# State-space heads in pairs, masks on the group scores, decays on ScalarE, dt as the second chunk

### What is the reference?

```python
def ssd_branch(z, xbc, dt_f_raw, dt_b_raw, ...):
    xbc = jax.nn.silu(dwconv_centred(xbc, conv_w, conv_b))
    xs, bm, cm = jnp.split(xbc, ...)          # 16 heads of 64; B and C of 4 groups
    dt = softplus(dt_raw + dt_bias)
    a = -exp(a_log) * dt                      # one for each direction
    y = ssd(xs * dt_f, a_f, bm, cm) + flip(ssd(flip(xs * dt_b), flip(a_b), flip(bm), flip(cm)))
    y = (y + xs * d_skip) * jax.nn.silu(z)
    y = y * rsqrt(mean(y * y, within the group) + eps) * norm_w

def ssd(xdt, a, bm, cm):                      # equal to the chunked form
    cs = cumsum(a)                            # decay from s to t: exp(cs[t] - cs[s]), s <= t
    y[t] = sum over s <= t of (cm[t] . bm[s]) * exp(cs[t] - cs[s]) * xdt[s]
```

### Which lines change?

- The heads are taken in 8 pairs. The products of the two heads of a pair alternate between output partitions 0 to 63 and 64 to 127. A pair is done in every second slot, from chunk 12 to chunk 26, and its rows two chunks earlier.
- The running sums are made four times over on the partitions. High and low parts lie below each other, so that one matmul with a contraction of 64 picks both, and the two heads use different halves of the array's rows.
- The scores of a group are multiplied by a 0/1 mask once, by VectorE as it reads them from PSUM. The mask additions are gone.
- ScalarE reads the broadcast sums from PSUM, takes max(0, column sum - row sum) in four pieces for each head, then one exponential over 768 columns. VectorE multiplies by the scores in one instruction over 768 columns, for all heads. GpSimd has no part in it.
- The dt chunk comes second instead of ninth. Its arithmetic, the sums, the turning of x and the products of x and dt are spread over chunks 2 to 8, the scores come after chunk 9.

```diff
-    out += [("dt", w_in, 0, 8, COL_DT, 128)]
+    out.insert(DT_CHUNK, ("dt", w_in, 0, 8, COL_DT, 128))
...
-HEAD_SLOTS = {14 + i: [i] for i in range(6)} | {20 + i: [6 + 2 * i, 7 + 2 * i] for i in range(5)}
-
-GROUP_END = {17: 0, 20: 1, 22: 2, 24: 3}
-POOL_HEADS = [6, 8, 10, 12, 14]
-DVE_HEADS = [h for h in range(HEADS) if h not in POOL_HEADS]
+DT_CHUNK = 1
+PAIR_SLOTS = [12, 14, 16, 18, 20, 22, 24, 26]
+
+GROUP_END = {PAIR_SLOTS[2 * g + 1]: g for g in range(GROUPS)}
+ROW_SLOTS = [c - 2 for c in PAIR_SLOTS]
...
+                def sums_of_a():
+
+                    a0, a1 = [a_rep[:, t, :, :].rearrange("p r e -> p (r e)") for t in range(TOK)]
+                    o = acc[2]
+                    mm(o[:, 0:256], a0, K("upper", 256), start=True, stop=False)
+                    mm(o[:, 128:256], a1, K("upper"), start=False, stop=True)
+                    mm(o[:, 256:512], a1, K("ones", 256), start=True, stop=False)
+                    mm(o[:, 256:384], a0, K("lower"), start=False, stop=True)
...
+                    mm(o[:, 96:128], K("lower"), a1, start=True, stop=True).then_inc(cs_done, 1)
...
+                def rows(p):
+
+                    if p == 0:
+                        pe.wait_ge(sc_ready, l * 4 + 2)
                     for d in range(2):
-                        e = 16 * d + h
-                        o, pick, t = acc[h % 2][:, d * SEQ:(d + 1) * SEQ], one_hot[:, e:e + 1].to_broadcast([32, P]), slice(d * SEQ, (d + 1) * SEQ)
-                        mm(o, pick, sums_hi[:, t], start=True, stop=False)
-                        last = mm(o, pick, sums_lo[:, t], start=False, stop=True)
+                        t = slice(d * SEQ, (d + 1) * SEQ)
+                        for i in range(2):
+                            e, r = 16 * d + 2 * p + i, slice(64 * i, 64 * i + 64)
+                            last = mm(acc[i][:, t], one_hot[r, e:e + 1].to_broadcast([64, P]), sums[r, t], start=True, stop=True)
                     last.then_inc(rows_ready, 1)
 
-                def head(h):
-
-                    g, b, lo = h // 4, acc[2 + h // 4 % 2], 64 * (h % 2)
-                    if h % 4 == 0 and g >= 2:
+                def heads(p):
+
+                    g = p // 2
+                    if p == 0:
+                        pe.wait_ge(sc_ready, l * 4 + 4)
+                    if p % 2 == 0 and g >= 2:
                         pe.wait_ge(y3_ready, l * 4 + g - 1)
-                    if h in POOL_HEADS:
-                        pe.wait_ge(v_pool, l * len(POOL_HEADS) + POOL_HEADS.index(h) + 1)
-                    else:
-                        pe.wait_ge(v_ready, l * len(DVE_HEADS) + DVE_HEADS.index(h) + 1)
-                    o = b[lo:lo + 64, (h // 2 % 2) * SEQ:(h // 2 % 2 + 1) * SEQ]
-                    e, cols = decay[:, h % 2, :, :], slice(h * 64, h * 64 + 64)
-                    mm(o, xdt[:, 0, 0, cols], e[:, 0, 0:256], start=True, stop=False)
-                    mm(o, xdt[:, 1, 1, cols], e[:, 1, 128:384], start=False, stop=False)
-                    mm(o[:, 0:P], xdt[:, 1, 0, cols], e[:, 0, 256:384], start=False, stop=False)
-                    mm(o[:, P:SEQ], xdt[:, 0, 1, cols], e[:, 1, 0:128], start=False, stop=True).then_inc(y_done, 1)
+                    pe.wait_ge(v_ready, l * 16 + 2 * p + 2)
+                    for d, t, e0, n, t0 in ((0, 0, 0, 256, 0), (1, 1, 512, 256, 0), (1, 0, 256, P, 0), (0, 1, 384, P, P)):
+                        for i in range(2):
+                            h = 2 * p + i
+                            o = acc[2 + g % 2][64 * i:64 * i + 64, p % 2 * SEQ + t0:p % 2 * SEQ + t0 + n]
+                            last = mm(o, xdt[:, d, t, h * 64:h * 64 + 64], decay[:, i, e0:e0 + n], start=e0 == 0, stop=e0 == 384)
+                    last.then_inc(y_done, 1)
...
                 def slot(c):
 
-                    for h in HEAD_SLOTS.get(c, []):
-                        head(h)
-                    for h in HEAD_SLOTS.get(c + 1, []):
-                        rows(h)
+                    if c in PAIR_SLOTS:
+                        heads(PAIR_SLOTS.index(c))
+                    if c in ROW_SLOTS:
+                        rows(ROW_SLOTS.index(c))
...
                         pe.sem_inc(waited, 1)
                         for i in range(2):
@@ -689,35 +707,21 @@
                                 last = nc.tensor.transpose(acc[0][:, k * 32:(k + 1) * 32], dta[:, i, t * P:(t + 1) * P],
                                                            kc[0:32, KC["ident"]:KC["ident"] + 32])
                         last.then_inc(dtT, 1)
-                    if c == 11:
+                    if c == 5:
...
+                        pe.wait_ge(sums_lo_ready, l * 2 + 2)
+                        turn_x(1, 2)
+                    if c == 9:
+                        pe.wait_ge(xdt_ready, l * 8 + 8)
+                        for g in range(GROUPS):
+                            ssd_scores(g)
...
-            with pool.Fori(0, DEPTH) as l:
-                for hd in POOL_HEADS:
-                    pool.wait_ge(exp_ready, l * 16 + hd + 1)
-                    pool.wait_ge(sc_ready, l * 4 + hd // 4 + 1)
-                    decayed(nc.gpsimd.tensor_tensor, hd).then_inc(v_pool, 1)
...
+                def drops(p, i):
+
+                    act.wait_ge(rows_ready, l * 8 + p + 1)
+                    h = 2 * p + i
+                    for e0, r0, n, k in ((0, 0, 256, 0), (256, 256, P, 2), (384, P, P, 1), (512, 256, 256, 3)):
+                        e = h + (16 if k >= 2 else 0)
+                        chain(A(decay[:, i, e0:e0 + n], acc[i][:, r0:r0 + n], ACT.Relu, bias=cs_tok[:, k, e:e + 1], scale=-1.0))
+
+                def heads_exp(p, i):
+
+                    chain.sync()
+                    A(decay[:, i, :], decay[:, i, :], ACT.Exp, scale=-1.0).then_inc(exp_ready, 1)
...
+                def late(c):
+                    if c - 1 in ROW_SLOTS:
+                        heads_exp(ROW_SLOTS.index(c - 1), 1)
...
+                for c in range(9):
                     multiplied(c, cx)
-                    if c == 7:
+                    if c == DT_CHUNK:
+                        act.wait_ge(dt_dve, l * 2 + 1)
+                        A(dts[:, 1, :], dts[:, 1, :], ACT.Exp).then_inc(dt_act, 1)
+                        split_hi(c + 2, cx, cr)
+                        act.wait_ge(dt_dve, l * 2 + 2)
+                        A(dts[:, 3, :], dts[:, 2, :], ACT.Ln).then_inc(dt_act, 1)
+                        continue
+                    q = c - (c > DT_CHUNK)
...
-                def heads_exp(hs):
-                    for h in hs:
-                        act.wait_ge(arg_ready, l * 16 + h + 1)
-                        e = decay[:, h % 2, :, :]
-                        for t, lo, hi, k in ((0, 0, 256, 0), (0, 256, 384, 2), (1, 0, 128, 1), (1, 128, 384, 3)):
-                            col = ncs[:, k, h + (16 if k >= 2 else 0):h + (16 if k >= 2 else 0) + 1]
-                            last = A(e[:, t, lo:hi], e[:, t, lo:hi], ACT.Exp, bias=col)
-                        last.then_inc(exp_ready, 1)
...
+                    late(c)
                     split_hi(c + 2, cx, cr)
...
-                def heads_arg(hs):
-                    for h in hs:
-                        dve.wait_ge(rows_ready, l * 16 + h + 1)
-                        if h >= 2:
-                            dve.wait_ge(y_done, l * 16 + h - 1)
-                        for t in range(2):
-                            last = tt(decay[:, h % 2, t, :], acc[h % 2][:, t * P:t * P + 384], K("mask_ssd", 384), ADD)
-                            if t == 0:
-                                chain(last)
-                        last.then_inc(arg_ready, 1)
-
-                def heads_decayed(hs):
-                    for h in hs:
-                        if h in DVE_HEADS:
-                            dve.wait_ge(exp_ready, l * 16 + h + 1)
-                            if h in (0, 4, 9, 13):
-                                dve.wait_ge(sc_ready, l * 4 + h // 4 + 1)
-                            decayed(tt, h).then_inc(v_ready, 1)
+                x, w, u_, ln = dts[:, 0, :], dts[:, 2, :], dts[:, 1, :], dts[:, 3, :]
+
+                def steps_of_dt():
+
+                    one, den = dts[:, 4, :], dta[:, 0, :]
+                    dve.wait_ge(dt_dve, l * 2 + 2)
+                    chain(ts(one, w, 1.0, None, ALU.is_equal))
+                    yield
...
+                    chain.sync()
+                    ts(dta[:, 1, :], den, pc1[0:32, P1["a_exp"]:P1["a_exp"] + 1], -1.0, MUL, MUL).then_inc(dta_ready, 1)
+
+                def heads_decayed(p, i):
+                    h = 2 * p + i
+                    dve.wait_ge(exp_ready, l * 16 + h + 1)
+                    dve.wait_ge(sc_ready, l * 4 + h // 4 + 1)
+                    tt(decay[:, i, :], decay[:, i, :], scores[:, h // 4, :], MUL).then_inc(v_ready, 1)
+
+                def mask_scores(g):
+                    dve.wait_ge(sc_done, l * 4 + g + 1)
+                    b, m = acc[g][:, :], scores[:, g, :]
```

(186 more changed lines are left out.)

132 lines of the change are left out of this document (40 added, 92 removed).

### What does the profiler show before the change?

One profiled execution on the slowest core, in us unless ns is written; L12 is line 12 of the kernel. 1 busy time (PEld: TensorE's weight loads), 2 busy tenths in 40 slices (PEclk: granted clock), 3 DMA queues, 4 the chain that ended last, 5 costly groups with the idle time before them and its releaser, 6 DMA issues.

```text
span 1850.9 us, 34143 instructions
## 1 busy us (share of the span) xinstructions
PE 1777.4 (96%) x12434; PEld 1621.4 (88%) x12446; DVE 1398.6 (76%) x2381; ACT 903.0 (49%) x1436; POOL 338.5 (18%) x296
## 2 busy tenths in 40 slices
PE   6999999999999999999999999999999989999997
PEld 5998879998998888999898888799979988979996
DVE  5768867777777868777789978866678997786667
ACT  5645455555654545555634554443344355443442
POOL 0001100000000200000089931000006995100000
PEclk9999999999999999999999999999999999999999
DMA  6543345555454345555454344555545444355552
GB/s 208 164 144 114 115 146 196 176 187 182 140 169 137 93 153 165 187 198 176 157 168 160 123 152 135 182 194 183 183 138 181 160 133 141 106 200 187 192 190 91
DMA packets 230972, 296.43 MB, mean 160 GB/s; under 512 B 5155, under 2 KB 198333, under 8 KB 230845
## 3 DMA queue, kind: packets, MB, share of 16 engines
q1 hardware_dynamic: 230008, 294.46, 49.1%
q10 hardware_dynamic: 837, 0.31, 0.1%
HBM read 293.70 MB, written 1.05 MB: 159 GB/s over the span
## 4 chain that ended last, share of the span: by engine, by line
PE 79%; DVE 11%; issue 4%; ACT 3%; DMA 1%; ACTq 0%; DVEq 0%; POOL 0%; another core or an unknown queue 0%; SPq 0%; POOLq 0%
PE bank L460 17%; PE bank L462 17%; PE bank L461 17%; PE bank L537 5%; PE bank L538 5%; PE bank L539 5%; DVE weights_lo L1365 3%; PE bank L509 2%; PE bank L511 2%; PE bank L510 2%; ACT weights_hi L989 1%; PE bank L529 1%; PE bank L527 1%; PE bank L528 1%; DVE decay L1576 1%
## 5 line engine op out<-in xcount | busy, mean ns | idle before, releaser
L460 PE MATMUL bank<-input_hi,weights_hi 128*128 128x256 f32 x2768 | 795.5, 287 | 4.6 <-DVE input_lo L1464 2.4
L461 PE MATMUL bank<-input_lo,weights_hi 128*128 128x256 f32 x2768 | 785.0, 284 | 0.0
L462 PE MATMUL bank<-input_hi,weights_lo 128*128 128x256 f32 x2768 | 784.7, 283 | 0.0
L1365 DVE TENSOR_TENSOR weights_lo<-raw_weights,weights_hi 128x1024 fp32r<-128x1024 f32 (+1 forms) x554 | 663.3, 1238 | 158.4 <-ACT weights_hi L989 150.8
L989 ACT ACTIVATE weights_hi<-raw_weights 128x1024 fp32r<-128x1024 f32 (+1 forms) x554 | 546.5, 1036 | 326.4 <-PE bank L462 159.0
L460 PEld LDWEIGHTS bank<-input_hi,weights_hi 128*128 128x128 f32 x2768 | 532.4, 192 | 15.4 <-issue 5.0
L461 PEld LDWEIGHTS bank<-input_lo,weights_hi 128*128 128x128 f32 x2768 | 532.8, 192 | 3.9 <-issue 1.9
L462 PEld LDWEIGHTS bank<-input_hi,weights_lo 128*128 128x128 f32 x2768 | 532.5, 192 | 0.0
L960 POOL TENSOR_SCALAR diagonals<-conv_padded,params_second_layer 128x256 f32<-128x256 f32 x120 | 179.2, 1493 | 0.0
L537 PE MATMUL bank<-weights_hi,hidden_hi 128*128 128x512 f32 x432 | 169.0, 391 | 2.5 <-DVE hidden_lo L1713 2.5
L538 PE MATMUL bank<-weights_lo,hidden_hi 128*128 128x512 f32 x432 | 168.8, 391 | 0.0
(11 more groups left out here) (278 smaller groups left out, 2172.9 us busy)
## 6 DMA issues: line engine op xcount, KB each, us to landing
raw_weights<-in_w_in SPq DMA_DIRECT2D x105, 1024.0 KB, 5.2
raw_weights<-in_w_ff SPq DMA_DIRECT2D x64, 1024.0 KB, 5.3
raw_weights<-in_w_ffn_up SPq DMA_DIRECT2D x44, 1024.0 KB, 5.1
raw_weights<-in_w_ffn_down SPq DMA_DIRECT2D x22, 1024.0 KB, 5.0
raw_weights<-in_w_out SPq DMA_DIRECT2D x16, 1024.0 KB, 5.1
raw_weights<-in_w_o SPq DMA_DIRECT2D x8, 1024.0 KB, 5.1
raw_weights<-in_w_diff_out SPq DMA_DIRECT2D x4, 1024.0 KB, 5.2
raw_weights<-in_w_moba_out SPq DMA_DIRECT2D x4, 1024.0 KB, 6.2
```

The source lines that it names most:

```text
L460: mm(o, w_hi, x_hi, start=first, stop=False, skip_group_check=quiet)
L461: mm(o, w_hi, x_lo, start=False, stop=False, skip_group_check=quiet)
L462: return mm(o, w_lo, x_hi, start=False, stop=last, skip_group_check=quiet)
L1365: tt(wlo[:, t, r], raw[:, s, r], whi[:, t, r].bitcast(f32), SUB).then_inc(w_ready, 1)
```

### How fast was the old version?

| | before |
|---|---|
| median of 3 runs | 1853.19 us |
| the profiled execution | 1852.68 us |
| its span | 1850.9 us |
| TensorE busy | 1777.4 us (96%) |
| VectorE busy | 1398.6 us (76%) |
| ScalarE busy | 903.0 us (49%) |
| GpSimd busy | 338.5 us (18%) |
| chain that ended last | TensorE 79%, VectorE 11%, issue 4%, ScalarE 3% |

### What was expected?

TensorE was taken to bound the rebuilt stretch; about 20 us a layer saved, less 6 us of stalls, left net 14 to 15, or 29 us over two layers: 1853.2 - 29 = 1824 us, range 1806 to 1845.

### Did it help?

New time over old: 0.9976, so close to no change.

The changed kernel takes 1849.41 us (median of 12 runs, 1847.8 to 1851.99), the kernel before 1853.98 us beside it (1852.52 to 1855.46). The ratio is 0.9976 with a 95% interval of 0.9968 to 0.9983: faster by 4.6 us, where 29 us were forecast.

A forecast was written before the change was run, and what follows sets the result against it.

The forecast's parts named there:

- The bound of the stretch: In the rebuilt stretch with the heads, TensorE is the bound, busy for 105.6 of 110 us, so its saved work moves the end.
- The overlap of the column halves: Head products alternating between column halves overlap: a pair needs about 1.6 us instead of 3.08, saving 12 us a layer.
- The rows: Stacked high and low parts halve the row matmuls, and row halves may overlap: 5 to 6 us less a layer.
- The waits ahead of the heads: TensorE's waits ahead of the head matmuls, 4.1 us a layer, shrink by perhaps 3 us.
- What the early chunks give back: Dt steps, masks and x times dt products among the convolution chunks, with norm stalls, cost 6 us a layer.
- The way to the other side: Column halves do not overlap, alternations add 26 us of switches, VectorE stalls stay: about 1862 us; chance of slower 0.07.

### Why the forecast of 1824 us was wrong

**Main cause.** The change took 16 us of TensorE work out of each of two layers, where 17 to 18 were foreseen, and the order in which it put the branch gave 13.5 us of it back: 9.5 us more waits of TensorE and 4.35 us of slow clock behind them in the first layer. The operations themselves are not at fault: with dt turned one chunk later, x one chunk earlier, and the norm's rounding put behind the next pair on ScalarE (and its low part one chunk later on VectorE), the same operations took 1822.6 us, against 1849.4 us as changed and 1854 us before.

The forecast's sum for a layer was 12 us from the heads, 5 to 6 from the rows and 3 from the waits ahead of the heads, less 6 us of new stalls. The trace of the first layer has 10.1 and 5.9 us, then 2.5 us lost instead of 3 gained, and 11.2 us of new stalls in the first ten chunks. The two terms that failed are the last two.

**The bound of the stretch: right.** The forecast said that TensorE sets the end where the heads are. When the two heads of a pair were put one after the other again, a pair went from 1.45 to 2.36 us and the kernel from 1849.4 to 1859.5 us.

**The overlap of the column halves: right, its gain somewhat too large.** Forecast 1.6 us for a pair instead of 3.08, 12 us a layer; measured 1.45 us and 10.1 us a layer. The 3.08 us were twice the distance of two heads of which the second had to wait for VectorE; with nothing to wait for, two heads on different halves took 2.36 us before the change too. The Trainium skill, page "TensorEngine Tiling (Array Packing)", section "Theoretical Speedup", states up to 2x for two tiles; the trace agrees, with 2.36 to 1.45 us, a factor of 1.6, for the products of two heads that follow each other, and 2 x 1.44 to 1.45 us against two heads that stand alone.

**The rows: right.** Forecast 5 to 6 us a layer, measured 5.9 us: 1.12 us became 0.43 us where two heads' rows stood together.

**The waits ahead of the heads: wrong in sign.** The forecast let them shrink from 4.1 by about 3 us a layer. They grew to 6.6 us. The step reasoned from busy time: VectorE was to be busy for 79 of 90 us, which left room. It was in fact busy for 79.2 of 110 us and ScalarE for 71.4, and still TensorE waited three times in a layer, because ScalarE's program has the normed group ahead of the next pair: it stood still for 2.48 us on VectorE's scaling while the pair's rows lay ready. It did so three times in the layer, for 2.5 to 3.9 us. With that order swapped on top of the two moves of dt and x, and VectorE's low part of the group one chunk later, the waits fell to 0.7 us a layer, and the kernel from 1836.3 to 1822.6 us.

**What the early chunks give back: right in kind, mis-sized.** The forecast put all new stalls at 6 us a layer, those at the norms included. In the first ten chunks of the first layer alone they were 11.2 us: 2.9 us for dt, 2.7 us for the products of x and dt, 1.2 us for the low weights behind the short chunk, and 4.35 us that no term of the sum had, because the granted TensorE clock fell to its 1.2 GHz level behind the first two waits. In the second layer the waits were the same and the slow clock cost 3.2 us in these chunks and about 1.5 us among the heads. Keeping TensorE busy with products on zeros during these waits, and changing nothing else, took the kernel from 1849.4 to 1842.0 us. Turning dt one chunk later gave 1841.7 us, and turning x one chunk earlier as well 1836.3 us.

**The way to the other side.** The forecast's case for a slower kernel, at 1862 us, was that the halves do not overlap and that each alternation between them adds a switch of about 0.1 us, 16 in a pair and 26 us in all. With only the 11 us of the rows against it that sum comes to 1868 us. The code changes the half 7 times in a pair, between its 8 products. No switch is to be seen: the 16 matmuls of a pair take 1.45 us in all, as much as the 8 of one head alone (1.44 us). The Trainium skill, page "TensorEngine Tiling (Array Packing)", section "Key Properties", states that a change of the tiling mode drains the engine, but not a change of the tile alone. The trace agrees: the pair alternates within one mode. Where full-array matmuls give way to the 64-column products, once a pair, the distance is 0.21 us (130.88 to 131.09 us) instead of 0.12.

**What stays open.** Why the granted clock fell behind some of these waits and not behind others; each kernel has one trace. How much of the last gain is ScalarE's new order and how much VectorE's, which were moved together. VectorE being late on its own account is small but real: when dt was moved later, a second wait of 1.4 us for low weights appeared in each layer.

### What carries over to other kernels?

When work is moved between the stages of a pipelined program, check for each consumer whether its input is there at the new place, instead of comparing busy shares: here every engine but TensorE had a quarter of its time free where the heads are, and the order on ScalarE and the slots of dt and x still cost 27 us. The mean also hides the tight places: VectorE was busy for 11.7 of the 12 us around the wait for dt. A wait of 3 us on a TensorE that was busy before can cost more than itself, by the slow clock behind it, which came to anything from nothing to 2.65 us here; if the wait can't be avoided, products on zeros in its place buy the clock back. When a large saving leaves little trace in the time, list the waits of the bound engine before and after: the new names in the list are the places to mend.

### What did the runs show of the hardware that was not expected?

- After a wait of 2.9 us the granted clock was at half for 6.8 us, and it came late: from 54.6 us, when the wait, begun at 52.0 us, was nearly over, so that it struck the work behind the wait. Waits of the same length did not all do so: the same wait in the second layer had 3.4 us at half behind it, the wait of 2.8 us ahead of the sixth pair none in the first layer and 3.4 us in the second, and the 2.7 us ahead of the scores 3.4 us in both layers, but none in the first layer when dt was turned later.
- Matmuls of 256 columns followed each other at 0.21 us instead of 0.12 us in the slow stretch, less than a factor of two.
- Two heads one after the other, on different column halves, took 2.36 us, and one head alone 1.44 us, so the second overlaps the first even without alternating. This held with no wait instruction between them, and in three slots of each layer of the kernel before with one that had nothing left to wait for. Of the 1.26 us that a pair saved on average, 0.91 us came from alternating and the rest from joining the heads.
- With the products alternating, the matmuls of a pair start in twos, 0.01 us apart, and one two of 256 columns follows the other after 0.21 us. The pair took as long as one head alone (1.45 and 1.44 us).
- A reciprocal of 32 x 256 elements took VectorE 1.74 us, while the other steps of dt on the same shape took 0.27 to 0.47 us. It is the longest step of the arithmetic that TensorE waited for, though not what it waited for last.
